# The causal mask of the diagonal tiles, added by a product of rounded operands

**Profiler page.** One profiled execution on the slowest core, in us unless ns is written; L12 is line 12 of the kernel. 1 busy time (PEld: TensorE's weight loads), 2 busy tenths in 40 slices (PEclk: granted clock), 3 DMA queues, 4 the chain that ended last, 5 costly groups with the idle time before them and its releaser, 6 DMA issues. The chain is left out here.

```text
span 3839.9 us, 49351 instructions
## 1 busy us (share of the span) xinstructions
PE 3372.4 (88%) x15712; PEld 2489.1 (65%) x15712; DVE 2035.1 (53%) x2846; ACT 1755.2 (46%) x3309; POOL 846.4 (22%) x779
## 2 busy tenths in 40 slices
PE   6999999999969888988888699988669999999990
PEld 5777888888857677777777544433346666666660
DVE  5454000000048888888888424344476666666656
ACT  4453100101046767676777402112236666665657
POOL 5111111111124334344434121111001111111110
PEclk9999999999979999999999899999869999999995
DMA  5112221222131122112111341131147676797958
GB/s 186 65 66 74 75 76 66 80 68 76 66 88 28 48 58 48 31 47 54 28 46 30 113 153 66 44 109 44 67 146 282 247 253 238 253 347 254 344 190 355
DMA packets 243116, 471.13 MB, mean 123 GB/s; under 512 B 25728, under 2 KB 104576, under 8 KB 234624
## 3 DMA queue, kind: packets, MB, share of 16 engines
q1 hardware_dynamic: 224224, 400.27, 31.1%
q0 software_dynamic: 18720, 68.54, 4.8%
HBM read 365.89 MB, written 102.89 MB: 122 GB/s over the span
## 5 line engine op out<-in xcount | busy, mean ns | idle before, releaser
L1075 POOL TENSOR_TENSOR C_att<-C_sig,C_prod 128x512 f32<-128x512 f32 (+2 forms) x320 | 337.5, 1061 | 515.8 <-DVE C_prod L1138 406.2
L351 PE MATMUL B_bank_acc<-h_h_hi,B_w_hi 128*128 128x512 f32 x1376 | 371.4, 392 | 0.0
L351 PE MATMUL B_bank_acc<-h_h_hi,B_w_lo 128*128 128x512 f32 x1376 | 368.1, 390 | 0.0
L351 PE MATMUL B_bank_acc<-h_h_lo,B_w_hi 128*128 128x512 f32 x1376 | 368.0, 390 | 0.0
L2053 DVE SCALAR_TENSOR_TENSOR G_gl<-w_wg,G_gf,G_gh 128x512 fp32r<-128x512 f32 x360 | 243.2, 747 | 234.3 <-PE G_bank_g L2134 145.2
L1244 DVE TENSOR_SCALAR C_nil<-all_const 128x128 fp32r<-128x128 f32 x1 | 0.7, 708 | 691.1 <-PEq L78 691.1
L508 ACT ACTIVATE B_cols_area<-B_bank_acc 128x512 f32<-128x512 f32 x128 | 66.1, 605 | 616.4 <-PE B_bank_acc L351 616.4
L2001 ACT ACTIVATE G_gh<-w_wg,G_gf 128x512 fp32r<-128x512 f32 x360 | 226.9, 711 | 201.3 <-PE G_bank_g L2130 104.2
L2161 PE MATMUL G_bank_y<-w_wd,G_aT 128*128 128x512 f32 x704 | 309.5, 593 | 0.0
L351 PEld LDWEIGHTS B_bank_acc<-h_h_hi,B_w_hi 128*128 128x128 f32 x1376 | 258.4, 188 | 56.9 <-issue 3.8
L351 PEld LDWEIGHTS B_bank_acc<-h_h_lo,B_w_hi 128*128 128x128 f32 x1376 | 258.4, 188 | 53.7
(11 more groups left out here) (333 smaller groups left out, 6626.9 us busy)
## 6 DMA issues: line engine op xcount, KB each, us to landing
w_wg<-in_we_gate_dram SPq DMA_DIRECT2D x64, 1024.0 KB, 6.5
w_wu<-in_we_up_dram SPq DMA_DIRECT2D x64, 1024.0 KB, 7.3
w_wd<-in_we_down_dram SPq DMA_DIRECT2D x32, 2048.0 KB, 10.7
proj_d<-B_cols_area SPq DMA_DIRECT2D x44, 1024.0 KB, 4.4
B_w<-in_w_in_dram SPq DMA_DIRECT2D x44, 512.0 KB, 4.5
E_gates<-proj_d SPq DMA_DIRECT2D x16, 1024.0 KB, 8.0
H_y<-y_d SPq DMA_DIRECT2D x16, 1024.0 KB, 20.6
C_d_qkvT<-proj_d SPq DMA_DIRECT2D x16, 768.0 KB, 5.1
```

The lines of the kernel that those rows point to most:

```text
L351: last = nc.tensor.matmul(acc[s][j][:, :], x[s][:, k, :], y[:, k, j * BLK:(j + 1) * BLK], start=(k == 0 and n == 0), stop=(k == KD - 1 and ...
L1075: nc.gpsimd.tensor_tensor(att[s % NATT][:, first:BLK], sig[s % NSIG][:, first:BLK], prod[s % NPROD][:, first + 1:BLK + 1], ALU.mult).then_ ...
```

**Starting point.**

| | us |
|---|---|
| median of three runs (3839.48 to 3842.48) | 3842.02 |
| the profiled execution's own time | 3841.6 |
| its span | 3839.9 |
| TensorE (PE) busy over the span | 3372.4 (88%) |
| VectorE (DVE) busy | 2035.1 (53%) |
| ScalarE (ACT) busy | 1755.2 (46%) |
| GpSimd (POOL) busy | 846.4 (22%) |
| stage from 1150 to 2060 us of the span, PE busy | 785.8 of 910 |
| the same stage, DVE busy | 768.5 of 910 |
| PE's wait for `sig` ahead of the scores in that stage | 80.4 |

**Task.**

```python
SB_HEADS, SB_HEAD_DIM = 8, 64
...
    def block(args):
        qi, i = args
        q_pos = i * SB_Q_BLOCK + jnp.arange(SB_Q_BLOCK)
        z = jnp.einsum('bhqd,bhkd->bhqk', qi, k).astype(jnp.float32) * scale
        mask = key_pos[None, :] < q_pos[:, None]
        log_beta = jax.nn.log_sigmoid(z)
        log_keep = jnp.where(mask, jax.nn.log_sigmoid(-z), 0.0)
        later = lax.cumsum(log_keep, axis=3, reverse=True) - log_keep
        a = jnp.where(mask, jnp.exp(log_beta + later), 0.0)
        return jnp.einsum('bhqk,bhkd->bhqd', a.astype(v.dtype), v)
```

**Change tried.** Two 128x128 tiles of the rounded float32 type are added. VectorE copies the identity and the mask table into them once, at the head of phase C, and the mask's product takes its two operands from them. TensorE waits for the copies once, ahead of the first scores, and ScalarE's and VectorE's waits on the same semaphore count two more.

```diff
-        nil = ph.sb("nil", [P, P], F32R)
+        nil, ident_r, neg_r = (ph.sb(n, [P, P], F32R) for n in ("nil", "ident_r", "neg_r"))
...
                     if i == j:
-                        last = nc.tensor.matmul(z[:, w - P:w], ident, neg, start=False, stop=True)
+                        last = nc.tensor.matmul(z[:, w - P:w], ident_r[:, :], neg_r[:, :], start=False, stop=True)
                     last.then_inc(z_done, 1)
...
                 v_turned(0, 0)
+                pe.wait_ge(one_set, NKEEP + 3)
                 for n in range(-SCORES, 0):
                     scores(0, n + SCORES)
...
-                act.wait_ge(one_set, NKEEP + 1)
+                act.wait_ge(one_set, NKEEP + 3)
                 for n in range(-WEIGHTS, 0):
...
                 nc.vector.tensor_scalar(nil[:, :], ident, 0.0, None, ALU.mult).then_inc(one_set, 1)
+                nc.vector.tensor_copy(ident_r[:, :], ident).then_inc(one_set, 1)
+                nc.vector.tensor_copy(neg_r[:, :], neg).then_inc(one_set, 1)
                 for k in keep:
...
-                dve.wait_ge(one_set, NKEEP + 1)
+                dve.wait_ge(one_set, NKEEP + 3)
```

**After the run.** The edit hardly moved the run time (-0.17%).

| | before | changed |
|---|---|---|
| median of 16 runs, us | 3840.63 (3836.05 to 3844.13) | 3833.81 (3830.21 to 3840.01) |
| ratio, 95% interval | | 0.9983 [0.9977, 0.9990] |
| span of the profiled execution, us | 3839.9 | 3831.1 |
| TensorE busy, us | 3372.4 | 3355.1 |
| first to last scores product of phase C, us | 1033.3 | 1028.2 |

The kernel got 6.8 us faster. The profiled execution shows a difference of 8.8 us, in parts: 0.6 us were there at the attention phase's first scores product (1111.0 and 1110.4 us), the phase's scores took 5.1 us less, 0.4 were given back between the last scores and the experts, and from the first product on gathered rows to the first norm of the last phase the experts took 916.0 us instead of 919.4, where nothing was changed. Only the 5.1 us can be tied to the change; they lie inside the interval of the measured gain, 3.8 to 8.8 us.

The account below looks back on a forecast made before the run. TensorE and VectorE were taken to share phase C's bound; 128 cheaper masks save 14 to 20 us, copies cost nothing, 50 to 70 per cent counts, near 10 us, giving 3832 us, range 3823 to 3840.

Parts of the forecast that it names:

- the place is the attention phase (C): The change acts only in phase C, in the 16 diagonal steps of each of eight heads: 128 products.
- TensorE and VectorE share the bound there: In phase C TensorE is packed for most of a head, and VectorE nearly full in some of the same stretches.
- only a part of the saving counts: In phase C, 7 to 14 us, near 10, of the 14 to 20 us saved was to count.
- The price of the new product: Phase C's rounded mask product: 0.11 us, one record in place of two, saving 0.11 to 0.16 us each, 14 to 20 us.
- The share that counts: In phase C's diagonal steps, 50 to 70 per cent of 14 to 20 us: 7 to 14 us, near 10.
- block 0 gains little: One group of diagonal steps, VectorE busy 4.94 of 5 us beside TensorE's 4.93: a shorter product gains little.
- block 1 loses a part to waiting: One group of diagonal steps, followed by TensorE busy 1.77 of 5 us: time saved ahead of it becomes waiting.
- The copies put at nothing: Two small added copies on VectorE, well under 1.5 us together, where it waits anyway: counted as nothing.
- The way to the slower side: Phase C: TensorE waits more, its clock halves more often, ending near 3850 us; slower by over 0.2% had chance 0.04.

**Why the prediction was right in its result, and wrong in two of its terms.**

The main cause: the mask's product in the rounded type costs 0.06 us instead of 0.22 on a packed TensorE (0.11 instead of 0.27 behind a product of 128 columns), 128 times, 20.5 us of that engine; a quarter of it, 5.1 us, reached the end of the attention phase (0.65 of 2.56 us a head), because in half of the 16 steps with a mask a result of another engine, mostly VectorE's, decided when the next product could start. The kernel went from 3840.63 to 3833.81 us. The forecast was 3832 us in a range of 3823 to 3840.

- That the place is the attention phase (C), that TensorE and VectorE share the bound there, and that only a part of the saving counts: right. With the rounded mask in query blocks 1 and 2 alone a head took 131.37 us, exactly as with all masks rounded; in blocks 0 and 3 alone it took 131.85, against 132.02 before. Half of the masks hold nearly all of the gain.
- The price of the new product, put at 0.11 us, and hence 0.11 to 0.16 us saved by each mask, 14 to 20 us in all: the upper end was right and the lower wrong. The 0.11 us came from a rounded product of 128 columns that follows another of 128. Behind a wider product the new mask costs 0.06 us. The plain mask costs 0.27 and 0.22 us in the same two places, so the saving is 0.16 in both. The error was to take the price of the old product from one place and that of the new from the other.
- The share that counts, put at 50 to 70 per cent: this step failed. It was 5.1 of 20.5 us, 25 per cent. I took for granted that a stretch in which TensorE is packed passes the saving on. Each head has four groups of four steps with a mask, one for each block of queries, and each group had 0.64 us to give. In query block 0's steps VectorE was busy for 12.24 of 12.30 us, and nothing came through. In block 3's steps 0.16 came through: the first two kept their length, since the products of the DeltaNet, which share TensorE's queue, start there behind values of ScalarE and VectorE that came no sooner (the wait for ScalarE's grew from 0.35 to 0.49 us), and in the third the product behind the mask starts 0.40 us after the mask's start with the rounded mask as with the plain one, held by VectorE's low part. In block 1's steps it was 0.28, as the waits of the last step grew by 0.31. Only block 2's steps, in which TensorE was busy without a break, gave 0.41; of the 0.23 us that they lost, 0.14 were lost in their first step, which ends right behind a sigmoid of ScalarE. That block 0 gains little and block 1 loses a part to waiting was foreseen; that block 3 loses three quarters and block 2 a third was not. With VectorE's scans halved the same change gave 1.26 us a head, and with ScalarE's sigmoids halved too 1.60, against 0.65; in the groups with a mask alone 1.40 and 1.54, against 0.85.
- The two errors worked in opposite ways: the saving was larger than the middle of 14 to 20 us and the share smaller, and about 10 us were forecast where the phase gave 5.1 and the whole kernel 6.8. That the time came out within 2 us of the forecast is in part luck. The 1.7 us between 5.1 and 6.8 are not explained by the attention phase: the expert stage, with no change in it, took 916.0 to 921.4 us in four kernels of this kind, and a kernel with the rounded mask in query blocks 1 and 2 alone, whose attention phase was shorter by 5.0 us, took 3839.21 us beside 3839.31 for the kernel before.
- The copies put at nothing: right. They run from 1091.43 to 1092.17 us in VectorE's queue, which soon after waits 14.88 us for ScalarE's values.
- The way to the slower side, a clock that falls more often because TensorE has less to do: it did not happen. In the six middle heads the granted clock was at 1.2 GHz instead of 2.4 for 17.07 us a head before and 16.50 after. The fall after the idle stretch is there in both: the clock was 0.50 of the full one from 1330 to 1335 us before and from 1328 to 1333 us after, behind 5 us in which TensorE was busy for 1.77 and 1.42.

**What to carry to other kernels.**

A product of a plain float32 type that only adds a constant mask can run on rounded operands at a quarter (0.06 for 0.22 us) to two fifths (0.11 for 0.27) of TensorE's time; but in a program whose engines take turns in a fixed order, what this brings is decided in each step by the next wait. A stretch in which TensorE is 98% busy (12.04 of 12.30 us in query block 0's steps before) is no proof that it is the bound: look at the other engine's queue in the same stretch for a single gap, and at what the next products start behind, and count the saving only where neither takes it back. Gaps in the other queue are no proof either: in query block 3's steps VectorE was idle for 2.6 of 11.8 us, and only a quarter of the saving came through. A product that starts some 0.05 us after the other engine's instruction on its operand or bank ends is most likely held by it, even where the profile brackets no wait, as the modelled duration of the product ahead covers short ones. And price the old and the new form in the same surroundings, by distances between starts.

**What the runs showed of the hardware.**

The groups of steps with a mask repeat within 0.03 us from head to head, so a trace resolves 0.1 us there, where the time of the kernel, with a spread of 8 us over 16 runs, does not; steps 4 to 15 alone scatter by 0.5 us (42.70 to 43.23 in the kernel before). The two kernels with half of the masks rounded differed from the kernel before by +0 and +4 us where their attention phase differed by -5.0 and +0.4: a difference of 4 or 5 us between two builds may lie outside of what was changed. A rounded product of 128 columns takes 0.11 us behind one of 128 and 0.06 behind a wider one: distances of 0.11 us are also those of the weight loads there (1343.74, 1343.85 and 1343.96 us in the changed kernel), so it is likely that in the narrow step the loads, not the columns, set the pace; no run varied the one without the other.
